# The indexer's head-weighted sum as a matmul, and a bisection on its midpoint alone

**Trace summary.** The page is one execution under the profiler, slowest core; times in us unless marked ns, Lnnn a source line. Parts: engine busy times, 40 slices in busy tenths (PEclk is TensorE's granted clock), DMA queues, the critical chain, the costliest instruction groups (busy, mean ns, idle before and its releaser), DMA issues.

```text
span 14464.8 us, 121162 instructions; the slowest of 8 cores (14387.3 to 14464.8 us)
## 1 busy us (share of the span) xinstructions
PE 7446.9 (51%) x25536; PEld 2651.3 (18%) x25536; DVE 6478.2 (45%) x10988; ACT 5581.3 (39%) x9206; POOL 3495.6 (24%) x4145
## 2 busy tenths in 40 slices
PE   0455563753747356374464536355265454536446
PEld 0122120220212112021121212112022121202112
DVE  0245446355344534545444354534624454463544
ACT  0234335344342433434434343433534343353443
POOL 0122122221322213232132323213123231323213
PEclk9666565665666656576576867658568675857657
DMA  8211110110212111021020202112012111202102
GB/s 113 68 56 48 35 65 9 64 42 1 72 37 72 34 43 58 5 72 34 0 89 23 85 18 72 34 33 66 8 34 74 50 55 35 66 8 72 34 0 78
DMA packets 271562, 674.36 MB, mean 47 GB/s; under 512 B 24944, under 2 KB 25072, under 8 KB 269040
## 3 DMA queue, kind: packets, MB, share of 16 engines
q1 hardware_dynamic: 263184, 619.69, 13.4%
q0 software_dynamic: 7664, 46.93, 2.5%
HBM read 675.69 MB, written 71.57 MB: 52 GB/s over the span
## 4 chain that ended last, share of the span: by engine, by line
PE 34%; DVE 21%; ACT 17%; issue 14%; POOL 8%; DMA 4%; DVEq 1%; another core or an unknown queue 1%; ACTq 0%; POOLq 0%; SPq 0%
PE ps L473 18%; ACT sb_arena L484 15%; PE pp L473 14%; DVE sb_arena L502 5%; POOL sb_arena L498 5%; DVE sb_arena L495 4%; DVE sb_arena L908 3%; DVE sb_small L502 3%; DVE sb_arena L498 2%; POOL sb_xh L498 2%; ACT L484 2%; POOL sb_arena L505 1%; DVE sb_arena L488 1%; DVE sb_small L491 1%; DVE sb_arena L491 1%
## 5 line engine op out<-in xcount | busy, mean ns | idle before, releaser
L473 PE MATMUL ps<-sb_arena 128*128 128x512 bf16 (+4 forms) x13568 | 3392.4, 411 | 1114.2 <-ACT sb_arena L484 541.8
L498 POOL TENSOR_TENSOR sb_arena<-sb_arena 128x512 bf16<-128x512 bf16 (+2 forms) x1504 | 1902.0, 1265 | 3742.2 <-ACT sb_arena L484 3391.0
L502 DVE SCALAR_TENSOR_TENSOR sb_arena<-sb_arena,sb_pvec 128x512 f32<-128x512 f32 x1792 | 1580.5, 897 | 831.4 <-ACT sb_arena L484 735.4
L473 PEld LDWEIGHTS ps<-sb_arena 128*128 128x128 bf16 (+1 forms) x13568 | 1376.7, 110 | 2960.3 <-issue 2161.5
L484 ACT ACTIVATE sb_arena<-ps 128x512 f32<-128x512 f32 (+5 forms) x2144 | 1161.6, 552 | 1873.8 <-POOL sb_arena L505 1308.5
L484 ACT ACTIVATE sb_arena<-sb_arena,sb_small 128x256 bf16<-128x256 f32 (+15 forms) x1056 | 866.2, 823 | 2052.5 <-DVE sb_small L502 1499.5
L484 ACT ACTIVATE sb_arena<-ps,sb_pvec 128x512 f32<-128x512 f32 (+1 forms) x1632 | 1158.6, 721 | 1200.7 <-PE ps L473 908.5
L473 PE MATMUL pp<-sb_arena 128*128 128x512 bf16 (+1 forms) x4864 | 1344.0, 440 | 447.8 <-POOL sb_arena L498 442.2
L846 PE MATMUL ps<-sb_identb,sb_arena 128*128 128x128 bf16 x544 | 68.1, 306 | 2403.8 <-DVE sb_arena L488 1411.6
L502 DVE SCALAR_TENSOR_TENSOR sb_arena<-sb_arena 128x512 f32<-128x512 f32 (+3 forms) x1120 | 889.1, 794 | 401.2 <-ACT sb_arena L484 338.8
L498 POOL TENSOR_TENSOR sb_xh<-sb_arena,sb_xh 128x1024 f32<-128x1024 f32 x320 | 746.9, 2347 | 1063.7 <-DVE sb_arena L498 1060.2
(11 more groups left out here) (86 smaller groups left out, 6302.3 us busy)
## 6 DMA issues: line engine op xcount, KB each, us to landing
sb_arena<-wb_up SPq DMA_DIRECT2D x352, 512.0 KB, 3.8
sb_arena<-wb_in SPq DMA_DIRECT2D x688, 256.0 KB, 2.6
sb_arena<-wb_down SPq DMA_DIRECT2D x32, 1536.0 KB, 11.5
sb_arena<-wb_down SPq DMA_DIRECT2D x32, 1280.0 KB, 7.1
sb_xh<-x SPq DMA_DIRECT2D x64, 512.0 KB, 6.3
sb_arena<-wb_or SPq DMA_DIRECT2D x128, 256.0 KB, 2.6
sb_arena<-wb_out SPq DMA_DIRECT2D x16, 2048.0 KB, 8.7
out<-sb_arena SPq DMA_DIRECT2D x64, 512.0 KB, 2.6
```

Source lines behind the costliest of these rows:

```text
L473: R.op("pe", lambda e, o=out, l=lhsT, r=rhs, s=start, t=stop: e.matmul(o, l, r, start=s, stop=t), reads=reads, writes=writes, signal=(stop ...
L498: R.op(eng, lambda e, o=out, a=in0, b=in1, p=op: e.tensor_tensor(o, a, b, p), reads=reads, writes=writes)
L502: e.scalar_tensor_tensor(o, a, s, b, p, q), reads=reads, writes=writes)
```

**Timings so far.**

- time, median of 2 runs: 14517.9 us (14443.96 to 14591.83)
- the profiled execution's own time: 14466.32 us
- its span on the slowest core: 14464.8 us
- TensorE matmuls busy: 7446.9 us (51%)
- VectorE busy: 6478.2 us (45%)
- ScalarE busy: 5581.3 us (39%)
- GpSimd busy: 3495.6 us (24%)
- chain that ended last: PE 34%, DVE 21%, ACT 17%, issue 14%, POOL 8%

**Reference program.**

```python
# per query block: indexer scores, then the 256 best keys of each query
dots = jnp.einsum('bqhd,bsd->bqhs', qib, k_idx).astype(jnp.float32) * (IDX_DIM ** -0.5)
score = jnp.einsum('bqh,bqhs->bqs', wb.astype(jnp.float32) * (IDX_HEADS ** -0.5), jax.nn.relu(dots))
causal = pos[None, :] <= tb[:, None]
score = jnp.where(causal[None], score, -jnp.inf)
_, sel = lax.top_k(score, n_sel)          # n_sel = 256
...
# beside it, a recurrent mixer on the same normalised input
rnn = rg_lru(xr, w_rg[l], b_rg[l], w_ig[l], b_ig[l], lru_lambda[l]) * jax.nn.gelu(yr)
merged = (jax.nn.sigmoid(gate_a) * jnp.dot(attn, w_o_attn[l])
          + jax.nn.sigmoid(gate_b) * jnp.dot(rnn, w_o_rnn[l]))
```

**Patch.** Per block the head weights are split into magnitudes and signs. The Relu on ScalarE takes the magnitude as its scale and writes bf16 into one of four buffers. For each query tile GpSimd writes eight diagonal matrices of the signs, and a second matmul for each head adds sign times Relu into a PSUM accumulator, which ScalarE or VectorE copies to `sc` after the eighth head. The bisection keeps only the midpoint and takes its step from a table, made once per tile; the lower bound is worked out after the last round. The attention stage has two scratch buffers `nr` in place of three.

```diff
--- before.py
+++ after.py
@@ -338,6 +338,9 @@
         xh = [sb("xh%d" % i, [128, D], F32) for i in range(4)]; t_xh = [Trk() for _ in range(4)]
         mergedT = sb("mergedT", [128, 8 * TB], BF16); t_merged = [Trk() for _ in range(8)]
         small = sb("small", [128, 64], F32)
+        ctab = sb("ctab", [128, NIT + 1], F32); t_ctab = Trk()
+        awsg = sb("awsg", [128, 64], F32); t_awsg = Trk()
+        rtab = sb("rtab", [128, NIT + 1], F32); t_rtab = Trk()
         t_small = {}
 
         def smc(name, c0, w=1):
@@ -379,7 +382,8 @@
         sqt = [LM.alloc(TB * 2, BF16, 64) for _ in range(2)]; t_sqt = [LM.trk() for _ in range(2)]
         wis = LM.alloc(4 * 8 * 4, F32); t_wis = [LM.trk() for _ in range(4)]
         sc = LM.alloc(S * 4, F32); t_sc = LM.trk()
-        rl = [LM.alloc(TB * 4, F32) for _ in range(2)]; t_rl = [LM.trk() for _ in range(2)]
+        rl = [LM.alloc(TB * 2, BF16) for _ in range(4)]; t_rl = [LM.trk() for _ in range(4)]
+        Dg = LM.alloc(8 * 128 * 2, BF16); t_Dg = LM.trk()
         _mo = LM.off
         mask = LM.alloc(S * 2, BF16); t_mask = LM.trk()
         junkD = ar_u8[:, _mo:_mo + S]; t_junkD = t_mask
@@ -387,7 +391,7 @@
         maskT = LM.alloc(16 * TB * 2, BF16); t_maskT = [LM.trk() for _ in range(4)]
         NPT = 4
         PT = [LM.alloc(TB * 2, BF16) for _ in range(NPT)]; t_PT = [LM.trk() for _ in range(NPT)]
-        nr = [LM.alloc(256 * 4, F32) for _ in range(3)]; t_nr = [LM.trk() for _ in range(3)]
+        nr = [LM.alloc(256 * 4, F32) for _ in range(2)]; t_nr = [LM.trk() for _ in range(2)]
         osb = [LM.alloc(TB * 4, F32, 65) for _ in range(2)]; t_osb = [LM.trk() for _ in range(2)]
         attnT = LM.alloc(8 * TB * 2, BF16, 64); t_attn = [LM.trk() for _ in range(8)]
         xrb = [LM.alloc(516 * 4, F32) for _ in range(2)]; t_xrb = [LM.trk() for _ in range(2)]
@@ -534,6 +538,8 @@
         mset("pool", ones64[:, :], 1.0, [t_ones64])
         mset("pool", onesf[:, :], 1.0, [t_onesf])
         mset("pool", small[:, :], 0.0, [])
+        for k_ in range(NIT + 1):
+            mset("pool", ctab[:, k_:k_ + 1], float(2.0 ** (-k_)), [t_ctab])
         ts("dve", bq8[:, :], pvc("bq", 0, 8, 64), 0.125, None, ALU.mult, None, [t_pvec], [t_bq8])
         act(stmp[:, 0:8], pvc("lam", 0, 8), AF.Exp, [t_pvec], [t_stmp], scale=-1.0)
         act(stmp[:, 8:16], stmp[:, 0:8], AF.Ln, [t_stmp], [t_stmp], bias=1.0, scale=1.0)
@@ -790,24 +796,38 @@
                 RNN_YIELDS = 8 * 14
                 ppp = -(-RNN_YIELDS // n_points)
 
+                wis_all = wis[:, 0:32]
+                ts("dve", awsg[:, 32:64], wis_all, 0.0, 2.0, ALU.is_ge, ALU.mult, t_wis, [t_awsg])
+                ts("dve", awsg[:, 32:64], awsg[:, 32:64], -1.0, None, ALU.add, None, [t_awsg], [t_awsg])
+                tt("dve", awsg[:, 0:32], wis_all, awsg[:, 32:64], ALU.mult, t_wis + [t_awsg], [t_awsg])
+                Dg3 = v3(Dg, 8)
+                rli = 0
+                sci = 0
                 for i in range(4):
                     ti = 4 * g + i
                     nk = 128 * (ti + 1)
+                    for h in range(8):
+                        ts("pool", Dg3[:, h, :], identb[:, :], awsg[:, 32 + 8 * i + h:33 + 8 * i + h], None, ALU.mult, None,
+                           [t_identb, t_awsg], [t_Dg])
                     for kb in range(0, nk, 512):
                         w = min(512, nk - kb)
+                        scp = psp[(sci // 2) % 2][:, (sci % 2) * 512:(sci % 2) * 512 + w]
+                        tscp = t_pp[(sci // 2) % 2][sci % 2]
+                        sci += 1
                         for h in range(8):
                             ps, tp = nxt()
                             mm(ps[:, 0:w], qiT3[:, h, 128 * i:128 * i + 128], kiT[:, kb:kb + w], True, True,
                                [t_qi[h], t_kiT], [tp])
-                            k = h % 2
-                            act(rl[k][:, 0:w], ps[:, 0:w], AF.Relu, [tp], [t_rl[k]])
-                            if h == 0:
-                                ts("dve", sc[:, kb:kb + w], rl[k][:, 0:w], wis3[:, i, 0:1], None, ALU.mult, None,
-                                   [t_rl[k], t_wis[i]], [t_sc])
-                            else:
-                                stt(sc[:, kb:kb + w], rl[k][:, 0:w], wis3[:, i, h:h + 1], sc[:, kb:kb + w],
-                                    ALU.mult, ALU.add, [t_rl[k], t_wis[i], t_sc], [t_sc])
+                            k = rli % 4
+                            rli += 1
+                            act(rl[k][:, 0:w], ps[:, 0:w], AF.Relu, [tp, t_awsg], [t_rl[k]],
+                                scale=awsg[:, 8 * i + h:8 * i + h + 1])
+                            mm(scp, Dg3[:, h, :], rl[k][:, 0:w], h == 0, h == 7, [t_Dg, t_rl[k]], [tscp], sig=True)
                             pump(ppp)
+                        if sci % 2 == 0:
+                            act(sc[:, kb:kb + w], scp, AF.Copy, [tscp], [t_sc])
+                        else:
+                            cp("dve", sc[:, kb:kb + w], scp, [tscp], [t_sc])
                     if ti >= 2:
                         Rr, t_R = smc("R", 20)
                         lo, t_lo = smc("lo", 21)
@@ -817,22 +837,21 @@
                         R.op("dve", lambda e, o=Rr, a=sc[:, 0:nk]: e.tensor_reduce(o, a, AX.X, ALU.max, apply_absolute_value=True),
                              reads=[t_sc], writes=[t_R])
                         tt("pool", sc[:, nk - 128:nk], sc[:, nk - 128:nk], negmask, ALU.add, [t_sc, t_tbl], [t_sc])
-                        ts("dve", lo, Rr, -1.0, None, ALU.mult, None, [t_R], [t_lo])
+                        ts("dve", rtab[:, :], ctab[:, :], Rr, None, ALU.mult, None, [t_R, t_ctab], [t_rtab])
+                        mset("dve", mid, 0.0, [t_mid])
                         for it in range(1, NIT + 1):
-                            stp = float(2.0 ** (1 - it))
                             if it % 2 == 1:
-                                stt(mid, Rr, stp, lo, ALU.mult, ALU.add, [t_R, t_lo], [t_mid])
                                 ts("dve", junkD[:, 0:nk], sc[:, 0:nk], mid, None, ALU.is_ge, ALU.add, [t_sc, t_mid],
                                    [t_junkD, t_cnt], accum=cnt)
                                 pump(ppp)
-                                ts("dve", dd, cnt, NSEL - 0.5, stp, ALU.is_ge, ALU.mult, [t_cnt], [t_dd])
+                                ts("dve", dd, cnt, NSEL - 0.5, 0.5, ALU.is_ge, ALU.subtract, [t_cnt], [t_dd])
                             else:
-                                stt(mid, Rr, -stp, lo, ALU.mult, ALU.subtract, [t_R, t_lo], [t_mid])
-                                act(junkS[:, 0:nk], sc[:, 0:nk], AF.Sign, [t_sc, t_mid], [t_junkS, t_cnt], bias=mid, scale=1.0,
+                                act(junkS[:, 0:nk], sc[:, 0:nk], AF.Sign, [t_sc, t_mid], [t_junkS, t_cnt], bias=mid, scale=-1.0,
                                     accum=cnt)
                                 pump(ppp)
-                                ts("dve", dd, cnt, 2.0 * (NSEL - 0.5) - nk, stp, ALU.is_ge, ALU.mult, [t_cnt], [t_dd])
-                            stt(lo, dd, Rr, lo, ALU.mult, ALU.add, [t_dd, t_R, t_lo], [t_lo])
+                                ts("dve", dd, cnt, nk - 2.0 * (NSEL - 0.5), 0.5, ALU.is_le, ALU.subtract, [t_cnt], [t_dd])
+                            stt(mid, dd, rtab[:, it - 1:it], mid, ALU.mult, ALU.add, [t_dd, t_rtab, t_mid], [t_mid])
+                        stt(lo, rtab[:, NIT:NIT + 1], -1.0, mid, ALU.mult, ALU.add, [t_rtab, t_mid], [t_lo])
                         ts("dve", mask[:, 0:nk], sc[:, 0:nk], lo, None, ALU.is_ge, None, [t_sc, t_lo], [t_mask])
                     else:
                         mset("pool", mask[:, 0:nk], 1.0, [t_mask])
@@ -877,7 +896,7 @@
                     if d >= -1 and n0 <= n1:
                         ca, cb_ = 128 * n0, 128 * (n1 + 1)
                         ta = 128 * (n0 - d)
-                        k = sidx % 3
+                        k = sidx % 2
                         tt("dve", nr[k][:, 0:cb_ - ca], lg[:, ca:cb_], T01[:, h, ta:ta + (cb_ - ca)], ALU.add,
                            [tlg, t_tbl], [t_nr[k]])
                         act(pt[:, ca:cb_], nr[k][:, 0:cb_ - ca], AF.Exp, [t_nr[k], t_negM], [tpt],
```

**Predicted.** Late scoring steps, paced by VectorE's accumulate at 0.85 us, were to become bound by a TensorE-ScalarE round trip. +0.35 ms there, +0.58 ms in mixer chunks and -0.23 ms in bisection made +0.70 ms: 15,200 us, range 14,450 to 15,850.

**Outcome.** The edit cost 9.1% of the run time.

The changed kernel takes 15736.1 us in the median, the kernel before 14461.8 us in the same rounds: a ratio of 1.0905, 95% interval 1.0857 to 1.0952. That is 1.27 ms more, and every core is longer. Times are medians of all runs of a kernel, while a ratio compares only its runs in the faster of two states that the chip shows whatever the kernel (4 of the 10 with the bisection alone), so that a ratio is not the quotient of two medians.

What follows compares the result with a forecast made beforehand.

Steps and rivals of the forecast that it cites:

- The direction and the mechanism: Scores: slower, as each head becomes a TensorE-ScalarE round trip; +0.70 ms in all, slower by over 2% given 0.73.
- both terms of loss: Scores: +0.35 ms for steps after the mixer's work runs out, +0.58 ms for steps sharing queues with it.
- The step where the mixer has run out: Late scoring steps: 0.85 us becomes 1.3 to 1.8 us, about 0.7 us more for some 496 steps, +0.35 ms.
- The steps shared with the mixer: Scoring steps among mixer work: its matmul groups stand inside the round trip, 4.5 us more for each of 128 chunks, +0.58 ms.
- The bisection: Bisection rounds: one of two small VectorE operations goes, about 0.26 us for each of 896 iterations, -0.23 ms.
- The other way out,: Mixer chunks shrink 3 us (-0.38 ms), pure steps take 1.3 us (+0.25 ms): 14,150 us; faster by over 2% given 0.13.

Runs made afterwards that it cites:

- the bisection alone: The kernel before with the diff's whole bisection part and nothing else, scores left on VectorE; ratio 0.9832 to the kernel before, median 14365.8 us.

**Why the prediction came out as it did.**

**The main cause.** The change made a pipeline into a ring. In TensorE's queue the sign matmul of a head, the second matmul that the change adds, stands directly behind its score matmul and waits for that head's Relu on ScalarE; the next head's score matmul stands behind both. Where nothing else runs, a head takes 2.11 us (0.14 from the Relu's end to the sign matmul, 0.52 to the next score matmul, 0.76 to its Relu, 0.69 for the Relu) where VectorE's accumulate had paced it at 0.855 us. It is shown by moving the sign matmul two heads later with all else as changed: the kernel took 14479 us, the kernel before 14448 us, so that the loss of 9.05% (15736 us against 14462) is gone. And making the old kernel's score matmul wait for the Relu of the head before, with no work added, cost 573 us. The Trainium skill, "TensorE: Matmul & The Clock Gate", section The mechanism, says that matmuls are strict FIFO in start and end. The changed kernel's rows agree: the next head's score matmul, which needs nothing of that Relu, started only 0.52 us after the sign matmul ahead of it. The same skill's "Perfetto Trace Analysis", section Matmuls, says to rotate independent matmul groups through PSUM banks so that the eviction of one overlaps the next; the changed kernel rotated through four banks still, and the order of its queue made them useless: 2.11 us a head, against 1.08 with the later sign matmul and the same four banks.

**The direction and the mechanism** were as predicted: slower, by this ring, inside the range of 14,450 to 15,850 us. The forecast of 15,200 us was 0.54 ms short of 15,736, and both terms of loss in its sum were too small.

**The step where the mixer has run out** was put at 1.3 to 1.8 us and +0.35 ms in all. It is 2.11 us. The prediction took the matmul's recorded 0.58 us for the time until the Relu can start, which is 0.76 us; 0.45 us for the second matmul, behind which the next one starts after 0.52; and the old Relu's 0.60 us, while the new one, with a per-row scale and a bf16 output, takes 0.69 us. It also took 0.7 us of loss on the mean because many steps were to be narrower than 512; from the loops, 432 of the 496 such steps are 512 wide and lose 1.25 us each, and only 64, 384 wide, go from 0.725 to 1.79 us. Together that is about 0.61 ms. The traces confirm it: from the mixer's last scan to the attention, summed over the blocks, the changed kernel takes 2282 us and the one with the bisection alone 1687, which is 0.60 ms less.

**The steps shared with the mixer** were put at 4.5 us more for each of its 128 chunks, 0.58 ms, an estimate with no row behind its size. From a block's first score matmul to the mixer's last scan, the changed kernel takes 3780 us in all and the one with the bisection alone 2820: 0.96 ms, or 7.5 us a chunk on average, and 12 to 14 us for two chunks among wide pieces (35.2 and 32.9 us, from 21.15 and 20.88). The prediction counted TensorE's groups of eight inside the ring. It left out what stands in ScalarE's queue between two Relus: of the 1160 us for which TensorE stood idle ahead of sign matmuls in these steps, ScalarE was in activations of the mixer for 320 and in its table loads for 110. That these are the whole shortfall of 0.38 ms was not tested.

**The bisection** was put at -0.23 ms. Alone, it brought 1.7% (ratio 0.983), 243 us with an interval of 160 to 324, of which 207 us show in the scores and bisection; this term was right.

**The other way out,** that VectorE's queue had stretched the mixer's chunks and its relief would shorten them, did not come: 1063 us came off VectorE and the chunks grew. Even with the ring opened by the later sign matmul, two of them took 22.1 and 18.6 us against 21.15 and 20.88, and all the steps shared with the mixer 2940 us against 2820 with the bisection alone.

**Why the score's part brings nothing even with the ring opened.** With the sign matmul two heads later a late step is 1.08 us, two matmuls of 0.54 us back to back, against 0.855 us by VectorE. TensorE has become the limit there, at its lower clock. In the scores and bisection this kernel takes 208 us more than the one with the bisection alone (4714 against 4506). After the mixer's last scan it is 87 us (1774 against 1687), about the 0.1 ms that 432 steps at 0.22 us come to; the other 120 us lie in the steps shared with the mixer and were not taken apart. The ratios, 1.003 and 0.983, put the difference at 0.29 ms, with an uncertainty of about 0.1 ms from their two intervals.

**What to carry to other kernels.**

When a matmul consumes what another engine makes of an earlier matmul, look at what stands between the two in TensorE's queue: it should be the producers of the next one or two items, or the two engines take turns. Price such a pair as a closed ring from the rows of both engines, including the time from a matmul's start to its reader's start and all that the other engine has queued in between, not by the busy time that is added. And compare the work moved with the pace it replaces: 0.855 us on VectorE was cheaper than two matmuls at 0.54 us.

**What the hardware showed that was not expected.**

In the kernel with the later sign matmul, TensorE was busy for all of 31 us of a late tile and its granted clock stayed at 0.50 throughout:

```profile
13866.00:13897.00 31.00, 30.98 (x58) 5.83 (x57) 1.38 (x2) 19.69 (x30) 0.00 (x0) 0.50 0.00 1
```

In the feed-forward stage of the kernel before, TensorE was granted 0.93 in a stretch in which it was busy for 38 of 50 us:

```profile
14300.00:14350.00 50.00, 38.09 (x165) 16.10 (x166) 31.80 (x34) 21.98 (x38) 27.84 (x40) 0.93 0.35 113
```

The Trainium skill, "TensorE: Matmul & The Clock Gate", section What's actually happening, says that activity releases the throttle; in these two stretches the busier one had the lower clock. What made the difference was not tried.

The Relu of 512 columns took 0.60 us with no scale and an f32 output, and 0.69 us with a per-row scale and a bf16 output. Other rows of the same profile point to the per-row operand: 112 copies of 512 columns from PSUM to bf16 without one took 0.60 us on the mean, and 672 activations of 512 columns from PSUM to bf16 with a per-row operand took 0.69. No run changed one of the two alone; over 1280 heads the 0.09 us are at most 0.12 ms.
